# Norm pieces ranked last on VectorE, and one exponential for both key tiles of a step

**Trace summary.** How to read it: one execution, slowest core, us unless ns; L and a number is a source line. 1 busy time by engine, 2 the same in 40 slices (tenths; PEclk the granted TensorE clock), 3 DMA queues, 4 the chain that set the end, 5 groups by cost and what they waited for, 6 DMA issues and landing times.

```text
span 2535.5 us, 66078 instructions; the slowest of 8 cores (2525.7 to 2535.5 us)
## 1 busy us (share of the span) xinstructions
PE 2164.4 (85%) x22232; PEld 1084.0 (43%) x22232; DVE 1116.6 (44%) x1851; ACT 1737.3 (69%) x2090; POOL 502.3 (20%) x436
## 2 busy tenths in 40 slices
PE   4675778799888997899978999989989988998974
PEld 2342344444444444444434444444444444444442
DVE  5263372732474236733275425355542264244204
ACT  2353575688667776677757677867788857878880
POOL 2131131322121112211122112122121121122102
PEclk9777889899999998899989999999999999999977
DMA  8687788887664456444644555455734553464440
GB/s 213 125 170 180 183 188 198 191 187 155 202 184 115 111 145 205 148 116 119 195 135 128 156 155 163 110 147 156 221 105 116 167 154 96 115 180 122 117 127 34
DMA packets 411563, 382.56 MB, mean 151 GB/s; under 512 B 251952, under 2 KB 318896, under 8 KB 405040
## 3 DMA queue, kind: packets, MB, share of 16 engines
q1 hardware_dynamic: 403824, 352.08, 49.3%
q0 software_dynamic: 7424, 26.25, 7.2%
HBM read 336.45 MB, written 83.76 MB: 166 GB/s over the span
## 4 chain that ended last, share of the span: by engine, by line
PE 68%; DVE 9%; issue 8%; ACT 5%; DMA 4%; POOL 3%; SPq 1%; DVEq 0%; ACTq 0%; POOLq 0%
PE ps L1243 41%; PE ps L1316 13%; PE ps L1284 9%; ACT sb_pt L1505 4%; PE ps L1295 1%; POOL sb_mvr L1913 1%; PE ps L1348 1%; DMA sb_kbuf<-ktd 1%; DMA ktd<-sb_sto 1%; PE ps L1338 1%; DVE sb_stt L1553 1%; DVE sb_fb L1823 1%; PE ps L1288 1%; DVE sb_stt L1555 1%; DMA sb_small<-small 1%
## 5 line engine op out<-in xcount | busy, mean ns | idle before, releaser
L1505 ACT ACTIVATE sb_pt<-ps,sb_small 128x1024 bf16<-128x1024 f32 (+3 forms) x1604 | 1461.0, 962 | 564.6 <-PE ps L1284 260.9
L1243 PE MATMUL ps<-sb_xTt,sb_wr 128*128 128x512 bf16 x2592 | 655.7, 386 | 48.3 <-DVE sb_rm L1758 12.1
L1316 PE MATMUL ps<-sb_vbuf,sb_pt 128*128 128x65 bf16 x10580 | 486.1, 198 | 43.6 <-DVE sb_maps L1623 28.7
L1316 PEld LDWEIGHTS ps<-sb_vbuf,sb_pt 128*128 128x128 bf16 x10580 | 391.3, 100 | 207.2 <-issue 203.4
L1284 PE MATMUL ps<-sb_QX,sb_kbuf 32*128 32x512 bf16 (+3 forms) x1600 | 290.7, 358 | 102.3 <-ACT sb_pt L1505 75.8
L1243 PEld LDWEIGHTS ps<-sb_xTt,sb_wr 128*128 128x128 bf16 x2592 | 228.3, 99 | 285.4 <-issue 88.9
L1284 PE MATMUL ps<-sb_QT,sb_kbuf 32*128 32x512 bf16 (+3 forms) x1608 | 290.5, 356 | 63.9 <-ACT sb_pt L1505 53.1
L1831 DVE SCALAR_TENSOR_TENSOR sb_fb<-sb_fb,ps 128x512 f32<-128x512 f32 x192 | 131.9, 687 | 345.0 <-PE ps L1243 258.1
L1913 POOL TENSOR_TENSOR sb_mvr<-sb_mvr,sb_expo 128x1 f32<-128x1 f32 x100 | 145.4, 1454 | 598.4 <-DVE sb_mvr L1561 593.2
L1243 PE MATMUL ps<-sb_xT,sb_wr 128*128 128x512 bf16 x768 | 200.8, 400 | 5.8 <-DVE sb_sto L1459 1.4
L1284 PEld LDWEIGHTS ps<-sb_QX,sb_kbuf 32*128 32x128 bf16 x1600 | 80.8, 91 | 268.8 <-issue 266.4
(11 more groups left out here) (127 smaller groups left out, 2176.2 us busy)
## 6 DMA issues: line engine op xcount, KB each, us to landing
sb_wr<-wbf_cb SPq DMA_DIRECT2D x412, 256.0 KB, 3.3
sb_kbuf<-ktd SPq DMA_DIRECT2D x218, 128.0 KB, 3.5
sb_vbuf<-vd SPq DMA_DIRECT2D x218, 128.0 KB, 4.4
sb_wbr<-wbf_br SPq DMA_DIRECT2D x64, 384.0 KB, 3.7
sb_row<-x_own SPq DMA_DIRECT2D x32, 512.0 KB, 6.3
hres<-sb_row SPq DMA_DIRECT2D x32, 512.0 KB, 5.7
sb_row<-x_oth SPq DMA_DIRECT2D x32, 512.0 KB, 5.9
sb_wv<-wbf_out SPq DMA_DIRECT2D x16, 1024.0 KB, 7.8
```

The source lines that it names most:

```text
L1243: ins = e.matmul(bank(k, n), lhsT=pairs[i][0], rhs=pairs[i][1], start=(i == 0), stop=(i == len(pairs) - 1))
L1316: ins = e.matmul(ps[:, a0:a0 + VCOL], lhsT=pt[:, t.kt % 2, c * 512 + qb * 128:c * 512 + (qb + 1) * 128], rhs=vb[:, kv, :], start=(s.first ...
L1505: e.activation(out=pt[:, par, :].rearrange("p (c q) -> p c q", c=2)[:, :, t.lo:t.hi], in_=ps[:, 2 * par * 512:(2 * par + 2) * 512].rearran ...
```

**Old kernel.**

| | value |
|---|---|
| median of 3 runs | 2538.53 us |
| profiled execution, own time | 2537.03 us |
| its span, slowest core | 2535.5 us (2525.7 to 2535.5) |
| granted TensorE clock, mean of the cores | 0.934 to 0.937 of full speed |
| busy in the span | PE 2164.4, DVE 1116.6, ACT 1737.3, POOL 502.3 us |
| chain that ended last | PE 68%, DVE 9%, issue 8%, ACT 5%, DMA 4%, POOL 3% |
| 130 to 430 us | PE 221.1, ACT 164.1, DVE 142.7 us busy of 300 |
| 1030 to 1330 us | PE 268.6, ACT 214.7, DVE 139.2 us busy of 300 |
| 1930 to 2230 us | PE 280.2, ACT 226.3, DVE 106.1 us busy of 300 |
| all exponentials of attention (L1505) | 1604, 1461.0 us busy |

**Task.**

```python
def reference(x, mem, ...):
    h = layer_norm(x, ln_in_g, ln_in_b)                    # (4, 8192, 1024)
    proj = h @ w_in                                        # pool, q, k, v, memory q, gates
    # branch A: causal pooling over windows 2/4/8/16, a linear map, a scale
    # branch B, 8 heads, two maps each:
    sc = q k^T / sqrt(32) - slope_h * distance             # causal, slope_h = 2**-(h+1)
    a = softmax(sc[0]) - lam * softmax(sc[1])
    att = rms_norm(a @ v) * (1 - lam_init)                 # v: 64 wide
    # branch C: cross-attention into 256 memory tokens, 4 heads
    # each branch * SiLU(gate), projected, merged by sigmoid gates, projected
    return layer_norm(2**0.25 * h + out, ln_out_g, ln_out_b)
```

**Modification.** Where both key tiles of a step span the same queries, in heads 3 to 7, one exponential now covers all four banks, 2048 columns at full width. It has one bias; the step of the bias between the two tiles moves into a factor on the first or the second tile's values (applied when they are copied out of PSUM, on VectorE only) and on its column of ones (written by GpSimd into each value buffer whenever the head changes; before, VectorE set ones in each buffer once). A value buffer's row grows from 65 to 66 elements. In the planner, the pieces of the norms during attention are kept in a list and booked on VectorE one at a time, only when nothing else is booked there and no head's end is within 1 us; the 6 us rule is replaced by at most two norms waiting.

```diff
+def merged_step(s):
+    return s.h >= EXACT and len(s.tiles) == 2 and len({(t.lo, t.hi) for t in s.tiles}) == 1
...
-            if self.attention and self.head_ends - CLEAR < self.t:
+            if self.attention and len(self.norms) > 1:
...
-        if kind in ACT_TIME:
+        if kind in ACT_TIME and kind != "v":
...
+            if self.attention:
+                self.norms.append(["fin", (s, tt), 0, rd, 0.0])
+                return
...
+        if self.attention:
+            self.norms.append(["ln", tile, 0, t, xfree])
+            return
...
+        if merged_step(s):
+            ex = [sum(ex) - 0.2]
...
+    def norm_pieces(self):
+
+        while self.norms and self.t < self.head_ends - QUIET:
+            n = self.norms[0]
+            what, key, stage, at, xfree = n[:5]
+            spans = self.lines["dve"].spans
+            at = max(at, spans[-1][1] if spans else 0.0, self.t - 0.2)
+            if at > self.t + 0.2:
+                return
+            if stage == 0:
+                a = self.book("dve", at, (what + "1",) + key)
+                n[4] = max(xfree, 0.0)
+                n.append(self.book("pool", a + 0.2, ("rstd", what) + key, RSTD) + 0.15)
+                n[2:4] = [1, a]
+            elif stage == 1:
+                a = self.book("dve", at, (what + "3",) + key)
+                n[2:4] = [2, max(a, n[5])]
+            elif what == "fin":
+                a = self.book("dve", at, ("fin4",) + key)
+                self.release("row", ("out",) + key, self.issue_dma(a, ("outst",) + key, 3.0))
+                self.norms.pop(0)
+            elif key[1] != "own":
+                end = self.book("dve", max(at, xfree), ("ln4",) + key)
+                self.release("row", key, end)
+                self.done[("xn",) + key] = end + 0.2
+                self.norms.pop(0)
+            elif stage == 2:
+                a = self.book("dve", at, ("ln4",) + key)
+                n[2:4] = [3, max(a, xfree)]
+            else:
+                self.by[("ln5",) + key] = "dve"
+                end = self.book("dve", at, ("ln5",) + key)
+                self.release("row", key, self.issue_dma(end - 0.6, ("hst",) + key, 3.0))
+                self.done[("xn",) + key] = end + 0.2
+                self.norms.pop(0)
+
     def urgent(self):
 
+        self.norm_pieces()
...
+    def scaled_by(self, i):
+
+        h = self.loads[i][1]
+        while i >= NVB and (self.loads[i - NVB][1] == h or max(self.loads[i - NVB][1], h) < EXACT):
+            i -= NVB
+            h = self.loads[i][1]
+        return i
...
+            if self.scaled_by(i) == i:
+                self.book("pool", max(free, 32.0, need - 13.0), ("scales", i), 0.7)
...
-MEM_AT, RSTD, CLEAR = 110.0, 1.4, 6.0
+MEM_AT, RSTD, QUIET = 110.0, 1.4, 1.0
...
-    vbufs = [sb("vbuf%d" % i, [128, 8, VCOL], BF16) for i in range(NVB)]
+    vbufs = [sb("vbuf%d" % i, [128, 8, ACOL], BF16) for i in range(NVB)]
...
+                    e.wait_ge(pool, nPOOL["scales", P.scaled_by(s.load)])
...
-            copy(store_tile(e, item)[:, :], psum(item))
+            _, s, st, tt = item
+            out = store_tile(e, item)[:, :].rearrange("p (h x) -> p h x", h=HEADS)
+            e.wait_ge(pe, nPE[item])
+            f0 = ((st == "own") * 2 + tt % 2) * HEADS
+            e.tensor_tensor(out=out, in0=psum(item).rearrange("p (h x) -> p h x", h=HEADS),
+                            in1=vscale[:, f0:f0 + HEADS].unsqueeze(2).to_broadcast([128, HEADS, DV]), op=ALU.mult).then_inc(sem, 1)
+            tally.mark(("read", item))
...
+                if merged_step(s):
+                    t = s.tiles[1]
+                    col = (((s.j - t.si) * 2 + (t.st == "own")) * 4 + t.kt) * HEADS + s.h
+                    e.wait_ge(pe, nPE["scores", s.no, 1])
+                    e.activation(out=pt[:, :, :].rearrange("p a (c q) -> p (a c) q", c=2)[:, :, t.lo:t.hi],
+                                 in_=ps[:, 0:2048].rearrange("p (g q) -> p g q", g=4)[:, :, t.lo:t.hi],
+                                 func=AF.Exp, bias=bmt[:, col:col + 1], scale=1.0).then_inc(act, 1)
+                    nACT.mark(("exp", s.no, 0))
+                    nACT.also(("exp", s.no, 1))
+                    continue
...
-        for i in range(NVB):
-            e.memset(vbufs[i][:, :, DV:VCOL], 1.0).then_inc(dve, 1)
-            nDVE.mark(("ones", i))
...
+            elif kind == "scales":
+                i = item[1]
+                h = LOADS[i][1]
+                if i == 0:
+                    e.wait_ge(S["const"], N["const"]["all"])
+                if i >= NVB:
+                    e.wait_ge(pe, nPE["values", LOADS[i - NVB][4].no])
+                e.tensor_copy(out=vbufs[i % NVB][:, :, DV:VCOL], in_=vones[:, h * 8:(h + 1) * 8].unsqueeze(2)).then_inc(pool, 1)
+                nPOOL.mark(item)
...
+def _tile_scales(step):
+
+    best = None
+    for i in range(128, 256):
+        want = i / 128.0 * math.exp(-step)
+        m, x = math.frexp(want)
+        even = math.ldexp(round(m * 256.0), x - 8)
+        off = abs(even / want - 1.0)
+        if best is None or off < best[0]:
+            best = (off, even, i / 128.0)
+    return best[1:]
...
+    fac = np.ones((2, 2, HEADS))
+    for st in range(2):
+        for h in range(EXACT, HEADS):
+            fac[st, :, h] = _tile_scales(SLOPES[h] * 128.0 * np.diff((own if st else oth)[:2])[0])
+    vones = np.zeros((128, HEADS, 8), f)
+    for kv in range(8):
+        vones[:, :, kv] = fac[kv // 4, kv % 2]
+    vscale = np.zeros((128, 4 * HEADS), f)
+    vscale[:, :] = fac.reshape(-1)
...
-                        bm[:, back, st, kt, h] = SLOPES[h] * (np.arange(128) + 128.0 * m - 512.0)
+                        bm[:, back, st, kt, h] = SLOPES[h] * (np.arange(128) + 128.0 * m - 512.0) - math.log(fac[st, kt % 2, h])
```

More of the change, by code:

```diff
@@ L2 @@
 import contextlib
+import math
 import numpy as np
@@ L66, in mark, with also @@
             self.at[key] = self.n
+    def also(self, key):
+        self.at[key] = self.n
     def __getitem__(self, key):
@@ L842, in run @@
         self.spent = 0.0
+        self.norms, self.head_ends = [], 1e9
         self.force = False
@@ L935, in run @@
         self.attention_end = self.t
+        self.head_ends = 1e9
+        while self.norms:
+            self.norm_pieces()
+            self.t += 0.05
         self.act_less = -0.2
@@ L987, in place_loads @@
                 self.book("sp", t, item, 0.45)
-MEM_AT, RSTD, CLEAR = 110.0, 1.4, 6.0
+MEM_AT, RSTD, QUIET = 110.0, 1.4, 1.0
 LOOK, PART_MM, SLACK, AHEAD_MAX, LATE_MAX, BEHIND_MAX, ACT_LESS = 6, 2, 0.2, 3.0, 0.5, 3.0, 0.2
-WIDTHS = (128, 512, 24, 4, 1, 128, HALO, 64, 4)
+WIDTHS = (128, 512, 24, 4, 1, 128, HALO, 64, 4, 4 * HEADS, 8 * HEADS)
 SMALL = [(sum(WIDTHS[:i]), sum(WIDTHS[:i + 1])) for i in range(len(WIDTHS))]
@@ L1054, in build @@
     small = sb("small", [128, NSMALL], F32)
-    identf, bmt, bg, psc, gsc, lamt, hv, invc, okm = (small[:, a:b] for a, b in SMALL)
+    identf, bmt, bg, psc, gsc, lamt, hv, invc, okm, vscale, vones = (small[:, a:b] for a, b in SMALL)
     maskb = sb("maskb", [128, 128], BF16)
@@ L1316, in tensor_program @@
                         ins = e.matmul(ps[:, a0:a0 + VCOL], lhsT=pt[:, t.kt % 2, c * 512 + qb * 128:c * 512 + (qb + 1) * 128],
-                                       rhs=vb[:, kv, :], start=(s.first and i == 0), stop=(s.last and i == len(blocks) - 1))
+                                       rhs=vb[:, kv, 0:VCOL], start=(s.first and i == 0), stop=(s.last and i == len(blocks) - 1))
                 ins.then_inc(pe, 1)
@@ L2048, in sync_program @@
                     e.wait_ge(pe, nPE["values", LOADS[i - NVB][4].no])
-                else:
-                    e.wait_ge(dve, nDVE["ones", i])
                 if si == j and i == min(n for n in range(len(LOADS)) if LOADS[n][0] == j and LOADS[n][2] == j):
@@ L2202, in _core_tables @@
         invc[:, g, :] = (1.0 / np.minimum(pos + 1, w)).astype(f)[None, :]
-    return tq, okm, bm.reshape(128, 512), hv, invc.reshape(128, 64)
+    return tq, okm, bm.reshape(128, 512), hv, invc.reshape(128, 64), vscale, vones.reshape(128, 64)
 _NC_CACHE = {}
@@ L2257 @@
                 halo[16 * i:16 * i + 16] = xb[k - 1, 112:128]
-        tq, okm, bm, hv, invc = _core_tables(r)
+        tq, okm, bm, hv, invc, vscale, vones = _core_tables(r)
         m = dict(common)
@@ L2264 @@
         m["tq"] = tq
-        m["small"] = np.ascontiguousarray(np.concatenate([ident, bm, bgate, pscale, dng, lam4, hv, invc, okm], axis=1))
+        m["small"] = np.ascontiguousarray(np.concatenate([ident, bm, bgate, pscale, dng, lam4, hv, invc, okm, vscale, vones], axis=1))
         in_maps.append(m)
```

**Estimate beforehand.** In attention TensorE was taken as fullest (280.2 of 300 us busy), in a fixed chain with ScalarE's exponentials. 2538.5 - 17 - 5 - 10 + 7 gave about 2514, stated as 2516 us, range 2492 to 2538.

**Effect.** Change in run time: -5.3%.

Median 2406.05 us (2397.81 to 2567.48, 4 runs) against 2539.76 us (2536.33 to 2602.79, 4 runs) of the kernel before. The highest run of each is left out of the ratio; in that of the kernel after, one die shows a granted clock of 0.85. The ratio is 0.9467 (95% interval 0.9427 to 0.9507): 5.3% faster, about 135 us. The profiled execution took 2397.81 us.

What follows compares the result with a forecast made beforehand.

Steps and rivals of the forecast that it cites:

- the price of the norm pieces: Norm pieces, then behind a head's ending on VectorE: taking about 10 of TensorE's 27.9 us of accumulator waits.
- the worth of the merge: Attention steps: 520 merged, some 75 us off ScalarE, of which 17 us plus perhaps 5 reach the end.
- waiting steps: The 123 attention steps where TensorE waited for ScalarE, 104.8 us in all; merging was to give 17 us there.
- The costs of the scaled values and of the copies of the ones: Value copies lose ScalarE as helper, GpSimd gets over a hundred short copies that values await: 7 us for both.
- the way to a slower kernel: Late copies of the ones and late norm pieces, with little gained, make it 2550 us; chance of slower 0.13.
- one half: Copies of the ones wait in GpSimd's order behind windows and powers: 0.1 us lost in each of 200 loads.
- The other half: Norm pieces, ranked last, come late and hold up a slot's projections: 2 us in each of 8 slots.
- start and end hardly change: The kernel's end and its first 130 us were to hardly change.

**Why the prediction was wrong.**

The direction was right and the size was missed: 2516 us forecast (2492 to 2538), 2406 us measured, 5.3% faster instead of 0.9%. The main cause of the gain is the booking of the norm pieces on VectorE. Put alone into the kernel before it made it 3.4% faster (86 us); with everything else of the change but the old booking the kernel took 2542.1 us, as before. With the old booking and its 6 us rule dropped it took 2528.3 us, and with the new booking and the rule kept 2400.7 us, so the rank of the pieces (with the limit of two norms waiting, which was always changed along with it) does it, and not the 6 us rule.

The step that failed is the price of the norm pieces. The prediction gave them about 10 of the 27.9 us in which TensorE waited for a head's accumulators, the largest wait with VectorE's name on it; they measured 86 us. Those waits did go, nearly all (2.1 us left). But whole norms booked ahead on VectorE also held up the emptying of the projections' two PSUM banks, and that isn't in any wait of a matmul for VectorE: the planner had nothing it could place, so the fixed order holds steps with scores and values alone, without fill (projections and the like), and TensorE's idle time in them is put down to ScalarE. Between slots 2 and 6, 32 of some 570 steps had no fill before and 27 had 2.8 us or more of it; with the norm pieces alone these became 6 and 5, and the waits for the exponentials fell from 67.8 to 34.9 us without any change to the exponentials. The prediction read those waits as ScalarE's own. That the two banks held the fill stands in the plan of the kernel before: it leaves 36 of these steps without fill, in all 36 with both banks taken and work ready but for a bank, in 29 with norm pieces on VectorE ahead of the reading that frees one. A third bank was not tried.

The second missed term is TensorE's clock, which the sum did not have. A gap could be followed by a stretch at half clock: the eight matmuls of a projection took 3.49 us after a 4.20 us stall, against 1.89 us elsewhere. From 430 us to just past the last head, the granted clock of one core was below 0.75 for 168 us before and 50 us after. Weighted with TensorE's busy time that is 61 against 17 us, so an estimate of 44 of the 135 us. The plan gives a lower one: its model times, in which the clock has no part, end at 2396.1 us before and 2277.9 us after, 118 us apart, which leaves 17 us for everything that the model does not have. How much of the gain is the clock is open between the two. The same two ends, which could be had before any run, were far nearer to the measured 135 us than the forecast's 22 us.

The third is the worth of the merge, though one exponential was priced rightly. That of 2048 columns was put at 1.97 us from two forms' durations and measured 1.966; the count was estimated at 520 and is 456, and ScalarE's saving at 75 us, where the exponentials measured 70 us less. The Trainium skill, "ScalarE: Activation LUTs", section "What ACT_TABLE_LOAD costs", has 280 ns and 0.833 ns a column with the bias in memory, about 1990 ns here, and an overlap of 93 ns back to back; the rows agree within 25 ns (1966 ns; two of 1112 ns in 2.11 us, an overlap of 114 ns). The prediction gave the merge 22 us, since only waiting steps would show it. With the merge taken out of the changed kernel it took 2456.8 us, so it is worth some 50 us. Executed in the order planned for two exponentials a step it gave about 22 us (2431.3 us), the very sum forecast. That is in part luck: the ratios leave some 14 us either way, and TensorE's waits for the exponentials, from which the forecast was made, fell only from 88.8 to 82.5 us. The rest came from the plan, which rations its fill by each step's length: with the merged step it keeps more projections for slot 7, the last (4022 matmuls against 3886), where TensorE then idles 38.7 instead of 59.4 us at a clock of 0.98 instead of 0.89. That step was left out: in a kernel planned from model times a shorter instruction also changes the order. And with the old booking of the norms the merge was worth nothing (2542.1 us): 47 steps stood empty instead of 32, so shorter steps most likely found no more fill ready. The two parts are worth 86 us and nothing alone, and 135 together.

The costs of the scaled values and of the copies of the ones were put at 7 us. The kernel with the norm pieces and plain values took 2452.3 us, with scaled values and copies 2456.8 us; the intervals allow from nothing to some 14 us. Of the way to a slower kernel one half did not occur: GpSimd's 178 copies of the ones took 0.22 us in the median, and no wait of TensorE is put down to them. The other half did, in small: early in attention, before 200 us, norm pieces came late, and TensorE waited 10.6 us in 4 waits for them, against 0.5 us before. That start and end hardly change held: the first slot ended at 210 us before and 208 us after, and from the last head's ending to the end of the span it was 58.5 us before and 58.4 us after.

Open is which of the norms matter more, those of the next slot or the final ones, and whether booking one piece at a time would do without the limit of two; neither was run alone.

**What to carry to other kernels.**

A wait table names who came last, not why nothing else was there to do. Where one engine's matmuls fill the gaps of another's chain, count the fill per step: empty steps beside overfull ones mean that the supply of ready work is broken, and then look at what stands in the emptying engine's order ahead of PSUM reads. Long work with slack (here norms of 5 us) goes into such an order in pieces, behind all that frees a bank.

Look for what idle time on TensorE costs in clock afterwards, and expect that of two changes that feed and drain the same queue one may pay only with the other. When a plan made of model times sets the order, mend its times along with the code, and read the end of the new plan before predicting: here it had 118 of the 135 us.

**What the runs showed of the hardware that was not expected.**

TensorE spent time at the lower clock though it was about 90% busy: from 430 us to just past the last head the cores 0 to 3 spent 158 to 168 us of 2046 below a granted clock of 0.75 before, and 40 to 50 us of 1906 after. By the two estimates above, 17 to 44 of the 135 us gained come from that.

An exponential across four PSUM banks, 128x2048, ran at the rate of the shorter ones: 1966 ns, against 1112 ns for 1024 and 470 ns for 256 columns.
